# The first norm's two multiplications in one operation, and the last norm's division moved to the turned rows

**Profile.** The page is one execution under the profiler, slowest core; times in us unless marked ns, Lnnn a source line. Parts: engine busy times, 40 slices in busy tenths (PEclk is TensorE's granted clock), DMA queues, the critical chain, the costliest instruction groups (busy, mean ns, idle before and its releaser), DMA issues.

```text
span 2276.1 us, 32071 instructions
## 1 busy us (share of the span) xinstructions
PE 2159.8 (95%) x13209; PEld 2031.6 (89%) x13209; DVE 978.9 (43%) x1490; ACT 903.7 (40%) x1269; POOL 1272.3 (56%) x972
## 2 busy tenths in 40 slices
PE   6999999999988999999999999999998889899998
PEld 4999997988887898999979999799888789799997
DVE  5121116447688465111251221634586864712122
ACT  3222323346664443323243232324676445422331
POOL 2666553444488464666646665354445955376662
PEclk8999999999999999999999999999999999899998
DMA  7555774322222283445554446543322235244431
GB/s 276 166 163 162 236 251 142 114 84 87 75 66 84 84 302 114 130 131 174 187 185 127 133 143 216 187 143 92 96 75 65 71 106 167 74 130 122 129 125 61
DMA packets 306921, 311.37 MB, mean 137 GB/s; under 512 B 9923, under 2 KB 285655, under 8 KB 306775
## 3 DMA queue, kind: packets, MB, share of 16 engines
q1 hardware_dynamic: 299671, 303.55, 42.5%
q10 hardware_dynamic: 7104, 5.77, 0.8%
HBM read 305.35 MB, written 3.93 MB: 136 GB/s over the span
## 4 chain that ended last, share of the span: by engine, by line
PE 72%; DVE 12%; ACT 8%; POOL 4%; issue 3%; DMA 1%; SPq 0%; DVEq 0%; ACTq 0%
PE X L580 55%; PE S L580 6%; PE Ab L580 4%; POOL w_lo L521 2%; POOL dec L545 1%; POOL dec L544 1%; PE S L697 1%; ACT w_hi L1012 1%; DVE lev_q L1740 1%; PE X L758 1%; PE S L787 1%; DVE mg_lo L1429 1%; DVE y L1543 1%; ACT p L1165 1%; DVE x L1545 1%
## 5 line engine op out<-in xcount | busy, mean ns | idle before, releaser
L521 POOL TENSOR_TENSOR w_lo<-raw,w_hi 128x512 fp32r<-128x512 f32 (+1 forms) x872 | 1179.3, 1374 | 949.8 <-ACT w_hi L1012 939.9
L1012 ACT ACTIVATE w_hi<-raw 128x1024 fp32r<-128x1024 f32 (+1 forms) x436 | 453.1, 1041 | 721.5 <-PE X L580 687.5
L580 PE MATMUL X<-h_hi,w_hi 128*128 128x384 f32 x1600 | 540.0, 338 | 13.8 <-DVE h_lo L1498 13.8
L580 PE MATMUL X<-h_lo,w_hi 128*128 128x384 f32 x1600 | 536.9, 336 | 0.0
L580 PE MATMUL X<-h_hi,w_lo 128*128 128x384 f32 x1600 | 536.9, 336 | 0.0
L580 PEld LDWEIGHTS X<-h_hi,w_hi 128*128 128x128 f32 x1600 | 301.9, 189 | 25.7 <-DVE h_lo L1498 17.1
L580 PEld LDWEIGHTS X<-h_lo,w_hi 128*128 128x128 f32 x1600 | 302.0, 189 | 0.0
L580 PEld LDWEIGHTS X<-h_hi,w_lo 128*128 128x128 f32 x1600 | 301.9, 189 | 0.0
L1554 DVE TENSOR_TENSOR prod<-X,silu 128x768 f32<-128x768 f32 x44 | 42.1, 957 | 566.2 <-PE X L580 566.2
L580 PE MATMUL X<-act_hi,w_hi 128*128 128x384 f32 x704 | 236.5, 336 | 0.0
L580 PE MATMUL X<-act_hi,w_lo 128*128 128x384 f32 x704 | 235.4, 334 | 0.0
(11 more groups left out here) (356 smaller groups left out, 3172.3 us busy)
## 6 DMA issues: line engine op xcount, KB each, us to landing
raw<-in_w_in SPq DMA_DIRECT2D x124, 512.0 KB, 3.8
raw<-in_ffn_gate SPq DMA_DIRECT2D x88, 512.0 KB, 3.8
raw<-in_ffn_up SPq DMA_DIRECT2D x88, 512.0 KB, 3.8
raw<-in_ffn_down SPq DMA_DIRECT2D x80, 512.0 KB, 3.5
raw<-in_ada_w SPq DMA_DIRECT2D x48, 512.0 KB, 4.0
hold<-in_ada_w SPq DMA_DIRECT2D x29, 512.0 KB, 5.4
first_w<-in_ada_w SPq DMA_DIRECT2D x16, 512.0 KB, 10.6
hold_a<-in_ada_w SPq DMA_DIRECT2D x16, 512.0 KB, 6.7
```

The source lines that it names most:

```text
L521: ins = nc.gpsimd.tensor_tensor(slot(w_lo, u)[:, part], raw_of(u)[:, part], slot(w_hi, u)[:, part], SUB)
L580: mm = nc.tensor.matmul(dst, w[:, k, m * 128:m * 128 + 128], r_, start=start and k + j == 0, stop=stop and k == u.nk - 1 and j == 2)
L1012: A(slot(w_hi, u), raw_of(u), ACT.Copy).then_inc(hi_ready[u.split], 1)
```

**Timings so far.**

| quantity | value |
|---|---|
| time, median of 3 runs | 2277.92 us (2274.94 to 2278.34) |
| the profiled execution, its own time | 2277.87 us |
| its span | 2276.1 us |
| mean granted TensorE clock | 0.983 |
| TensorE matmul busy | 2159.8 us (95%) |
| VectorE busy | 978.9 us (43%) |
| ScalarE busy | 903.7 us (40%) |
| GpSimd busy | 1272.3 us (56%) |
| the chain that ended last | PE 72%, DVE 12%, ACT 8%, POOL 4%, issue 3%, DMA 1% |

**Reference program.**

```python
def rmsnorm(x, g):
    xf = x.astype(jnp.float32)
    xf = xf * lax.rsqrt(jnp.mean(xf * xf, axis=-1, keepdims=True) + EPS)
    return (xf * g.astype(jnp.float32)).astype(x.dtype)

def modulate(x, g, shift, scale):
    return rmsnorm(x, g) * (1 + scale) + shift

def trunk_layer(x, cond, p, l, ctx, rows, cols):
    mod = jax.nn.silu(cond) @ p['ada_w'][l] + p['ada_b'][l]
    m = jnp.split(mod[:, None, :], 9, axis=-1)
    h = modulate(x, p['norm_pre'][l, 0], m[0], m[1])
    y = swiglu(h, p['ffn_gate'][l, 0], p['ffn_up'][l, 0], p['ffn_down'][l, 0])
    x = x + 0.5 * m[2] * rmsnorm(y, p['norm_post'][l, 0])
    ...
    x = x + 0.5 * m[8] * rmsnorm(y, p['norm_post'][l, 2])
    return x, new_ctx
```

**Modification.** In the first norm the 4 operations that multiply `x` by the inverse root and the 16 that multiply the result by the scales become 16 operations that do both, and the scales are taken right after the reciprocal. In the last norm `x` is multiplied by the root and `y` is added as it is, so that `x` is root times the wanted result. TensorE turns the root into token-per-partition form, VectorE inverts 128 x 3 values of it, and the copies out of PSUM multiply by them. The other norms are as before.

```diff
+    r_tok, o = at("r_tok", [128, NB], f32, o)
...
             y_sums()
+
+
+            pe.wait_ge(S["ada_copied"], seen.value("group"))
+            pe.wait_ge(S["root_ready"], 6 * DEPTH)
+            for b in range(NB):
+                mm = nc.tensor.transpose(S6[:, b * 128:b * 128 + 128], root[:, b * 128:b * 128 + 128], ident)
+            mm.then_inc(S["tok_ready"], 1)
...
                 act.wait_ge(S["y_turned"], n + 1)
-                A(x_out[:, b, a * 512:a * 512 + 512], ((X[0], X[1])[b][:, a, :] if b < 2 else (Ab, S7)[a][:, :]), ACT.Copy) \
+                act.wait_ge(S["tok_root"], 1)
+                A(x_out[:, b, a * 512:a * 512 + 512], ((X[0], X[1])[b][:, a, :] if b < 2 else (Ab, S7)[a][:, :]), ACT.Identity,
+                  scale=r_tok[:, b:b + 1]) \
                     .then_inc(S["y_out_ready"], 1)
...
                 step(V.reciprocal(root[:, :], root[:, :]))
-                for c in range(4):
-                    t = slice(2 * c, 2 * c + 2)
-                    made = marked(V.tensor_tensor(sq[:, t, :], x[:, t, :], wide(root[:, :], 2), MUL))
                 first = [u for u in PHASES["first"] if u.last]
                 ada_take(first[0])
                 scales(0, 0)
-                dve.wait_ge(S["dve_step"], made)
                 for k in range(KT):
                     for g, (t0, t1) in GROUPS:
-                        ins = V.tensor_scalar(sq[:, k, t0:t1], sq[:, k, t0:t1], mA[:, k, g:g + 1], None, MUL)
+                        ins = V.scalar_tensor_tensor(sq[:, k, t0:t1], x[:, k, t0:t1], mA[:, k, g:g + 1], root[:, t0:t1], MUL, MUL)
                 made = marked(ins)
                 ada_take(first[1])
...
+            def last_post():
+
+                dve.wait_ge(S["root_ready"], seen.next("root_ready"))
+                for c in range(4):
+                    t = slice(2 * c, 2 * c + 2)
+                    step(V.tensor_tensor(x[:, t, :], x[:, t, :], wide(root[:, :], 2), MUL))
+                    if c < 3:
+                        V.tensor_tensor(x[:, t, :], x[:, t, :], y[:, t, :], ADD).then_inc(S["x_ready"], 2)
+                    else:
+                        for k in (2 * c, 2 * c + 1):
+                            V.tensor_tensor(x[:, k, :], x[:, k, :], y[:, k, :], ADD).then_inc(S["x_ready"], 1)
+                    if c == 0:
+                        dve.wait_ge(S["tok_ready"], 1)
+                        step(V.reciprocal(r_tok[:, :], S6[:, 0:T:128]))
+                        dve.sem_inc(S["tok_root"], 1)
...
-                post()
+                if L + 1 < DEPTH:
+                    post()
+                else:
+                    last_post()
             for n in (3, 5):
                 b = n % NB
                 dve.wait_ge(S["y_turned"], n + 1)
-                V.tensor_copy(x_out[:, b, 512:], X[0][:, 1, :] if b == 0 else S7[:, :]).then_inc(S["rows_out_ready"], 1)
+                V.tensor_scalar(x_out[:, b, 512:], X[0][:, 1, :] if b == 0 else S7[:, :], r_tok[:, b:b + 1], None, MUL) \
+                    .then_inc(S["rows_out_ready"], 1)
```

More of the change, by code:

```diff
@@ L258, in build @@
                  "st_in st_exp q_dec_ready k_dec_ready kn_ready kn_copied st_ready st_taken o_ready o_taken bg_ready "
-                 "sig_ready acc_ready mg_ready y_turned y_out_ready rows_out_ready stored_a stored_c stored_s stored_y s_in_s ctx_c_in v_ready c_keys_ready").split()
+                 "sig_ready acc_ready mg_ready y_turned y_out_ready rows_out_ready tok_ready tok_root stored_a stored_c stored_s stored_y s_in_s ctx_c_in v_ready c_keys_ready").split()
         S = {n: sem(n) for n in names}
```

**Estimate beforehand.** Both edits shorten serial VectorE chains that TensorE waits for; the stretch between is bound by TensorE. Gains of about 2.2 us (last norm) and 1.6 us (first norm) make 3.8 us, 0.17%: 2274.1 us, range 2271.0 to 2277.0.

**After the run.** About level: a run takes 0.21% less time than it did.

The changed kernel took 2272.13 us (median of 15 runs, 2270.79 to 2274.51) against 2277.70 us before (15 runs, 2274.94 to 2278.40). The ratio is 0.9979, with a 95% interval of 0.9971 to 0.9987, that is 4.8 us less (3.0 to 6.6). The profiled execution spans 2269.8 us against 2276.1 us.

The account below looks back on a forecast made before the run.

Parts of the forecast that it names:

- within 0.2%: Whole kernel: the time stays within 0.2% of before, with 2274.1 us just inside; chance 0.61.
- faster by more: First and last norm: combined operations get through beside GpSimd, hand-over hidden; 5.4 us gained, 2272.5 us; chance 0.34.
- tail: Last norm: the 2.56 us reciprocal leaves the chain, a 128x3 one of about 0.35 us replaces it; gain about 2.2 us.
- front: First norm: scales start sooner and 16 combined operations end by 37.8 us against 39.44 before; gain about 1.6 us.
- middle: Stretch between the two edits: bound by TensorE, it should only shift.
- hand-over: Last norm: a semaphore step beside the 128x3 reciprocal on VectorE, between first and second tile pair, together about 0.35 us.
- scaled copies: Last norm: the copies that multiply should cost what the plain ones did.
- All three counts: First norm: of the combined operations four end by 30.0 us, four by 35.6 us, eight by 37.8 us.
- the price of one combined operation: First norm: 0.27 us each without GpSimd, from six similar operations in 1.60 us; 4.3 us in all.

**Why the prediction was right in direction and range, and where it fell short.**

The forecast was 2274.1 us, within 2271.0 to 2277.0, a gain of 3.8 us, with 0.61 on "within 0.2%" and 0.34 on "faster by more". The kernel took 2272.13 us, 0.21% less. With 4.8 us (3.0 to 6.6) the measured gain is larger than the forecast, and by a hair on the side that had 0.34. What the runs show as caused by the edits is 3.7 us: 2.31 us at the end, where a reciprocal of 2.56 us left the chain of waits, and 1.40 us at the start, where 16 operations did the work of 20. A third part in the profiled executions neither edit made:

| part | forecast | measured |
|---|---|---|
| tail: end of the last product to the end of the span | 2.2 us | 2.31 us (18.99 to 16.68) |
| front: start of the first norm's reciprocal to TensorE's first product | 1.6 us | 1.40 us (17.46 to 16.06) |
| middle: first to last product | 0 | 2.8 us in the two profiled executions |

**The tail, right.** The argument was that the 2.56 us reciprocal over 128x384 leaves the chain and a 128x3 one comes on it with a hand-over, about 0.35 us. It came to 0.24 us. The scaled copies were put down as costing the same; they cost a little more, 0.75 us instead of 0.69 on VectorE and 0.69 instead of 0.60 on ScalarE. With the last norm's change alone the tail was again 16.68 us, and the kernel ran at 0.9990 of the time before (0.9981 to 0.9999), 2.3 us (0.2 to 4.3).

**The front, right in mechanism, short in size.** The argument was that the scales run ahead of the four operations that make GpSimd's first low parts (end forecast 28.9 us, measured 28.83), that four of the 16 combined operations pass before GpSimd, four share its stretch at one per GpSimd operation, and eight follow. All three counts came true. The term that was mis-sized is the price of one combined operation: 0.27 us was read off a 1.60 us stretch that counted six operations. The first and last of these were cut by the stretch's edges, so it held fewer than six. The true price is 0.33 us: with GpSimd held back until they were complete the 16 took 5.36 us, not 4.3. So they took 9.41 us beside and behind GpSimd, not 8.9, and ended at 38.26 us, not 37.8. Part of that error was cancelled by luck: the scales ended 3.96 us behind the reciprocal's start, where the forecast had 4.2. With the first norm's change alone the front was 16.06 us as in the whole change, and the ratio was 0.9995 (0.9986 to 1.0004), which by itself does not tell 1.4 us from nothing.

**What the combined form is worth.** With the scales taken sooner but the two multiplications apart, the kernel was no faster (1.0005, 0.9996 to 1.0014): long operations and GpSimd's held each other up (5.72 instead of 3.56 us for four on VectorE, 6.84 instead of 5.60 us for four on GpSimd), and the first product came 0.6 us later than before. The traces close the account. In each order four VectorE operations are drawn out by GpSimd's four, and together they take longer than the same operations without it by about as much: 3.6 us before (the copy and three small operations for the scales: 0.77, 1.11, 1.19 and 1.19 us instead of 0.17 each), 4.1 us with the scales sooner and the multiplications apart, 4.05 us in the changed kernel (9.41 instead of 5.36). So moving the scales ahead gained nothing: other operations took their place. What gained is the work itself: 16 combined operations take 5.36 us, the 4 and 16 separate ones 7.32 us (3.56 and 3.76), 2.0 us less. Less the 0.5 us by which the four now pay more and 0.1 us of small items, that is the measured 1.40 us.

**The middle, not foretold.** The prediction said that the stretch between the edits only shifts. In the two profiled executions it was 2.8 us shorter, and all of that sits in four stretches of 2.5 to 45 us in the mixers and the product behind the second, where TensorE ran at another granted clock: 250 matmuls of one stretch took 44.93 us at a mean of 0.92 before and 42.80 us at 1.00 after; 178 of another took 31.57 us at 1.00 before and 33.16 us at 0.95 after. That the earlier front earns this was tested and fell: with the new front alone the middle was 2215.37 us, with the old front and the new tail 2212.15 us. The times say the same of each half. The new front alone gained 1.1 us (at most 3.2), not the 4.0 us that it would with the middle; the new tail alone gained 2.3 us (at most 4.3), not 5.1. The ratios of the two halves, 0.9995 and 0.9990, multiply to 0.9985, which is 3.4 us, close to front and tail without a middle gain. The changed kernel with one more wait for GpSimd, which did not hold it back, came to 0.9984 (0.9975 to 0.9993), 3.6 us. The first comparison's 4.8 us has 3.0 to 6.6 us as its interval, so it holds the 3.7 us of front and tail. Its excess over them is no more than the kernel before itself moved between the two comparisons: a median of 2277.70 us in the first and 2276.41 us in the second, where it ranged from 2274.15 to 2278.84 us in 33 runs.

**What stays open.** All four traces with the new tail have middles of 2212.0 to 2213.4 us, the three with the old tail 2213.2 to 2215.4 us. But the traces are single executions, some fast and some slow for their kernel: the one with the new front alone was the slowest of 11, the one with the new tail alone the second fastest of 11. Moved to the median time of their kernels, those of the second comparison come to middles of 2213.3 to 2213.6 us (before, each half alone, the changed kernel with one more wait) and 2214.1 us (the scales sooner, the multiplications apart). This is an estimate that takes front and tail as fixed. It speaks for scatter; in the first comparison the same estimate leaves 2.1 us between before and after (2214.8 and 2212.7 us). A small systematic part can't be excluded, below what the timed ratios resolve (about 2 us either way). Why the granted clock falls where it does in one execution and not in another was not shown. Whether the true effect lies past 0.2% is not settled by the runs: the causes that are shown sum to 3.7 us, 0.16%.

**What to carry to other kernels.**

Where VectorE's operations share a stretch with GpSimd's, count the operations that meet, not their columns: here four of VectorE's met four of GpSimd's in every order, and nearly each paid about 1.0 us on top of its own time, whether it had 16 or 768 columns. So moving operations out of the stretch gained nothing while others moved in. Joining two multiplications into one gained, because it takes less time of its own. A division by something that is alike along an axis can wait until the data lie so that it is a handful of values, if the form before it can be scaled instead. A unit price should be read from whole operations, not from a stretch that cuts them.

**What the runs showed of the hardware.**

- An increment that stands in VectorE's queue behind 16 operations had released GpSimd by 30.18 us, while those operations ended at 38.06 us. Only with a wait for the last one's own signal did it come after them (GpSimd started at 34.75 us).
- Beside GpSimd a `scalar_tensor_tensor` of 128 columns took 1.36 us and one of 256 columns 1.49 us, against 0.35 and 0.48 us alone; a `tensor_tensor` of 768 columns took 2.03 us against 0.96, and one of 16 columns 1.19 us against 0.17. Each is about 1.0 us more. A `tensor_scalar`, with one tensor as input, grew too (16 columns: 1.19 us against 0.17). A transpose did not (0.44 us beside GpSimd, 0.45 us without), and a copy of 16 columns took 0.77 us in one kernel and 0.17 us in another.
- GpSimd's four operations took 4.93 us where one small VectorE operation grew beside them, 5.39 us beside the combined ones, and 6.84 us where two of 768 columns were among those that they met (one GpSimd operation there took 1.98 us).
- A reciprocal over 384 columns took 2.56 us, where a product of 768 columns took 0.96 us; one over 3 columns took 0.17 us.
